# Idle products ahead of the first weights and inside them, and two items of the engine orders moved

**Profiler page.** How to read it: one execution, slowest core, us unless ns; L and a number is a source line. 1 busy time by engine, 2 the same in 40 slices (tenths; PEclk the granted TensorE clock), 3 DMA queues, 4 the chain that set the end, 5 groups by cost and what they waited for, 6 DMA issues and landing times.

```text
span 369.4 us, 6660 instructions; the slowest of 8 cores (366.4 to 369.4 us)
## 1 busy us (share of the span) xinstructions
PE 351.2 (95%) x2382; PEld 328.9 (89%) x2382; DVE 248.1 (67%) x665; ACT 228.8 (62%) x454; POOL 159.3 (43%) x131
## 2 busy tenths in 40 slices
PE   6699999999999999999999999999999999989992
PEld 5699988889999999999888999999988898979881
DVE  2998667837478456445453964846787798787865
ACT  2559694646476726442454646454877587998952
POOL 0003448310537717260005305643443529887990
PEclk9698899999999999999999999999889999998998
DMA  7999530342633043303240480132857528993401
GB/s 180 326 332 339 218 114 2 49 182 62 197 114 115 0 152 99 95 3 113 102 128 0 122 242 11 29 129 93 268 173 245 192 77 312 297 355 116 131 13 58
DMA packets 19985, 53.41 MB, mean 145 GB/s; under 512 B 5472, under 2 KB 7520, under 8 KB 19952
## 3 DMA queue, kind: packets, MB, share of 16 engines
q1 hardware_dynamic: 19808, 52.96, 44.6%
q10 hardware_dynamic: 144, 0.03, 0.0%
HBM read 51.64 MB, written 0.56 MB: 141 GB/s over the span
## 4 chain that ended last, share of the span: by engine, by line
PE 81%; DVE 6%; ACT 4%; POOL 3%; DMA 3%; issue 2%; SPq 1%; DVEq 0%; ACTq 0%
PE J L744 55%; PE PV L1157 6%; PE T L1056 6%; PE S L1135 5%; POOL W L647 3%; DMA WVFRAW<-in_w_first 3%; ACT W L642 2%; PE S L744 2%; PE T L744 2%; DVE fl L1690 1%; PE PV L1171 1%; PE PV L744 1%; DVE L L1209 1%; PE PV L1428 1%; PE S L1413 0%
## 5 line engine op out<-in xcount | busy, mean ns | idle before, releaser
L647 POOL TENSOR_TENSOR W<-WRAW,W 128x1024 fp32r<-128x1024 f32 x45 | 108.1, 2419 | 136.8 <-ACT W L642 136.4
L744 PE MATMUL J<-W,hT 128*128 128x256 f32 x744 | 98.4, 288 | 2.0 <-POOL W L647 1.1
L744 PE MATMUL J<-hT,W 128*128 128x512 f32 (+3 forms) x512 | 98.6, 348 | 0.0
L744 PEld LDWEIGHTS J<-W,hT 128*128 128x128 f32 x744 | 92.9, 194 | 2.9 <-DVE W L647 1.0
L744 PEld LDWEIGHTS J<-hT,W 128*128 128x128 f32 x512 | 85.2, 190 | 7.2
L642 ACT ACTIVATE W<-WRAW 128x1024 fp32r<-128x1024 f32 x48 | 49.3, 1053 | 4.2 <-DMA WRAW<-in_w_in 4.0
L1061 ACT ACTIVATE PT<-T 128x512 fp32r<-128x512 f32 (+2 forms) x56 | 24.5, 484 | 19.6 <-PE T L1056 16.8
L1177 ACT ACTIVATE L<-L,negm 128x640 f32<-128x640 f32 (+2 forms) x24 | 23.3, 970 | 20.8 <-DVE negm L1209 20.7
L1065 DVE TENSOR_TENSOR PT<-T,PT 128x512 fp32r<-128x512 f32 (+2 forms) x56 | 28.7, 548 | 3.0 <-ACT PT L1061 2.8
L647 POOL TENSOR_TENSOR WR<-WRRAW,WR 128x1024 fp32r<-128x1024 f32 x11 | 26.1, 2395 | 10.1 <-ACT WR L642 10.1
L1135 PE MATMUL S<-KX,QX 128*128 128x512 f32 (+2 forms) x96 | 23.7, 355 | 0.0
(11 more groups left out here) (205 smaller groups left out, 590.5 us busy)
## 6 DMA issues: line engine op xcount, KB each, us to landing
WRAW<-in_w_in SPq DMA_DIRECT2D x48, 512.0 KB, 5.5
WRRAW<-in_w_out SPq DMA_DIRECT2D x16, 512.0 KB, 7.3
xt<-in_xt SPq DMA_DIRECT2D x8, 512.0 KB, 11.8
XN<-in_x_rows SPq DMA_DIRECT2D x8, 512.0 KB, 11.5
BIAS_B<-cum_forget SPq DMA_DIRECT2D x8, 512.0 KB, 6.6
HK<-in_ext_bias SPq DMA_DIRECT2D x8, 192.0 KB, 3.8
WVFRAW<-in_w_first SPq DMA_DIRECT2D x4, 264.0 KB, 9.6
X<-in_x_rows SPq DMA_DIRECT2D x2, 512.0 KB, 5.5
```

The costliest lines, as they stand in the source:

```text
L647: eng.tensor_tensor(parts[LO], raw, parts[HI].bitcast(F32), ALU.subtract)\
L744: mm = nc.tensor.matmul(products, lhsT, rhs, start=(m == 0), stop=(m == per - 1))
```

**Timings so far.**

| what | value |
|---|---|
| time, median of 3 runs | 373.87 us (373.21 to 392.46) |
| profiled execution, its time | 371.17 us |
| profiled execution, span of the slowest core | 369.4 us (core 2) |
| spans of cores 0 to 7 | 368.4, 366.9, 369.4, 367.9, 367.0, 367.9, 366.4, 368.1 us |
| mean granted TensorE clock of cores 0 to 7 | 0.968, 0.972, 0.965, 0.969, 0.970, 0.968, 0.980, 0.971 |

**Reference program.**

```python
def layer_ab(x, norm_g, w_in, rel_bias, f_bias, w_out):
    h = rms_norm(x, norm_g)
    proj = h @ w_in
    qa, ka, va, qb, kb, vb, f_logit, gate = split_cols(
        proj, [W_A, W_A, W_A, W_B, W_B, W_B, N_HEADS_B, W_A + W_B])
    ya = chunked_relbias_attention(...)
    yb = forgetting_attention(...)
    y = jnp.concatenate([ya.reshape(b, s, W_A), yb.reshape(b, s, W_B)], axis=-1)
    return x + (y * jax.nn.silu(gate)) @ w_out
```

**Modification.** More idle products ahead of the first group (31 instead of 20), 6 more between the first and the second quarter of the first group; in VectorE's order `rows.2.2` moves behind `probs.2.0 gated.1.5`, and in GpSimd's order `short` moves behind `lo.3.1 lo.4.0 lo.4.1`.

```diff
-IDLE_MATMULS = 20
+IDLE_MATMULS = 31
+FILL_MATMULS = 6
...
-K.2.2 K.2.3 rows.2.2 probs.2.0 gated.1.5 added.2.0 G.2.1 probs.2.1 gated.2.0 added.2.1 rows.2.3 gated.2.1 rows.2.4
+K.2.2 K.2.3 probs.2.0 gated.1.5 rows.2.2 added.2.0 G.2.1 probs.2.1 gated.2.0 added.2.1 rows.2.3 gated.2.1 rows.2.4
...
-zeros lo.1.0 lo.1.1 lo.2.0 fold lo.2.1 ones lo.3.0 pack short lo.3.1 lo.4.0 lo.4.1 lo.5.0 lo.5.1 lo.6.0 lo.6.1 lo.7.0
+zeros lo.1.0 lo.1.1 lo.2.0 fold lo.2.1 ones lo.3.0 pack lo.3.1 lo.4.0 lo.4.1 short lo.5.0 lo.5.1 lo.6.0 lo.6.1 lo.7.0
...
                 if gr.first and block == 0:
+                    if m == 2 * len(terms):
+                        for n in range(FILL_MATMULS):
+                            nc.tensor.matmul(S[0][:], IDLE[:, 0:P], IDLE[:], start=True, stop=True)
                     if m % (2 * len(terms)) == 0:
                         pe.wait_ge(s_first_lo, k // 2 + 1)
```

**Estimate beforehand.** TensorE was taken to bound the kernel, busy 95% of the span and 81% of the chain of waits. Sum: 373.87 - 1.7 - 0.5 = 371.7 us, with 369.8 to 373.5 in 8 of 10 cases.

**After the run.** Run time stayed within half a per cent, down by 0.44%.

| | before | after |
|---|---|---|
| median time, 21 runs each | 372.58 us | 371.05 us |
| ratio of the comparable runs | | 0.9956, 95% interval 0.9937 to 0.9974 |
| span of the slowest core in the profiled execution | 369.4 us | 368.5 us (core 2) |
| median span of die 0, die 1 | 368.2, 367.4 us | 367.7, 364.8 us |
| median granted clock of die 0, die 1 | 0.969, 0.970 | 0.957, 0.985 |

The ratio leaves out executions in which one die was over 1% behind the other at a lower clock or the time was over 1.5% above the fastest, 10 of the 21 of after (where die 0 is always behind); the plain medians give 0.9959.

What follows compares the result with a forecast made beforehand.

Steps and rivals of the forecast that it cites:

- the sum: Whole kernel: 373.87 - 1.7 (clock kept up at the start) - 0.5 (moved row maxima) = 371.7 us.
- Longer idle and fill products keep the clock up at the start: Start, core 2: eleven more idle products end near 10.4 us, pause shrinks to 1.2 us, six fill products cover most of the next gap.
- Worth 1.7 us on the slowest core: Start, core 2: 66 products took 10.20 us against 8.48 on core 6, whose clock stayed up; 1.7 us to gain.
- The stretch at 0.81 is not changed: Early part of the kernel: the stretch at granted clock 0.81 holds until 40.6 us and is expected unchanged.
- strongest way to the other side: Start: idle products overrun early data on some cores, and added activity brings the 0.81 stretch forward 10 us, costing 1.9 us; 375.5 us.
- Its other half: Start: the idle products overrun the data on cores where it comes early, such as core 6; no separate size given.
- Nothing behind the start swallows the lead: After the start: nothing on VectorE or in transfers swallows the 1.7 us; core 6 kept its lead, ending 3.0 us before core 2.
- Moving the packing gives nothing, since the split behind it waited for ScalarE: GpSimd's order: moving the short tile's packing gains nothing, as the split behind it waited for ScalarE, not for GpSimd.
- The moved maxima take away 0.51 us of waiting: At 211.98 us: gating and transposed weights ahead of the row maxima remove a 0.51 us wait of TensorE.

**Why the prediction came out right in time, and where its steps missed.**

The prediction was 371.7 us, the measured time 371.05, inside the range, and the ratio 0.9956 (0.9937 to 0.9974) is a small gain as forecast. The number owes something to luck: the sum took 2.2 us off 373.87 us, the median of three runs, and the median of 21 is 372.58, so the gain was 1.5 to 1.6 us and not 2.2. The steps behind the number held in part.

1. *Longer idle and fill products keep the clock up at the start.* Right: the half clock that held until 18 us (on seven of the eight cores) is 1.00 now, on every core that was profiled.
2. *Worth 1.7 us on the slowest core.* Too large. The group behind the first 72 products starts 0.75 us earlier on core 2 and 0.96 us in the mean of the cores; the first key product, at 46 us, 0.8 us in the mean (1.0 on die 0, 0.6 on die 1). The 1.7 us were the difference between two cores whose data came at different times; with the clock up, core 2 waited 0.78 us for a later quarter of the weights instead.
3. *The stretch at 0.81 is not changed.* Wrong. It began 3 to 4 us earlier on die 0 (at 20 us instead of 23 on core 2). On die 0 a second one came from 70 to 85 us, and a third of some 15 us from 314 us on cores 2 and 3 and from 322 us on cores 0 and 1; the prediction had neither. The early start was its strongest way to the other side, 10 us earlier at a cost of 1.9 us, which is 0.19 of the length. That price is too high: 48 products of one group took 6.67 us at 0.81 and 5.96 at full clock, 12% longer, which is 0.11 of the length, 1.6 us for 15 us. The part from 67 to 85 us shows the same 1.6 us: 17.3 to 17.4 us on die 0 against 15.7 on die 1. The 375.5 us given for that case do not follow from its terms either, as 373.87 and 1.9 are 375.8. Its other half, idle products that overrun the data, came in small: five cores started the real products without a wait, and the second quarter's products began 0.4 us later in the mean, less than the clock gave.
4. *Nothing behind the start swallows the lead.* Right only where the chip grants 0.81 from 20 to 42 us. There TensorE is the slow side, and the change without the moved packing measured 0.9959 (0.9941 to 0.9977). On two chips with full clock in that stretch the products alone measured 0.9998 (0.9982 to 1.0014) and 0.9996 (0.9973 to 1.0020): TensorE came earlier to the transposes of the row statistics and waited there 1.10 and 1.64 us in the mean of the cores, against 0.2 to 0.6 us and 1.07 us in kernels with the old start on the same chips.
5. *Moving the packing gives nothing, since the split behind it waited for ScalarE.* Wrong, and this was a misread row: I looked at the split of the next block of weights (at 70.9 us, after 7.1 us of idling) and not at what the moved work stood in front of. That was the split lo.3.1, which slid beside VectorE's scan. The scan took 4.09 us instead of 2.50. With the packing moved alone the kernel took 0.9967 and 0.9971 of the time of before on two chips, 1.4 us of mean span. With the packing moved and the split held beside the scan by one wait, on a third chip, it took 1.0007 (0.9988 to 1.0026), and 0.6 and 0.6 us of waiting were back on TensorE. And where a core came late to the scan with the packing at its old place, the scan took 2.45 to 2.49 us and the waits were gone (three cores of two kernels), so it is the meeting of the two instructions and not the place of the packing that counts.
6. *The moved maxima take away 0.51 us of waiting.* That wait went, and another of 0.33 us for the gate came in its place. On five of eight cores 0.1 us is left of it; on the other three TensorE then waited for the maxima, which come later now. On core 2, the slowest, the stretch from 210 to 226 us (from the second window's first product with the one packed half tile to the first with the other) grew from 16.01 to 16.37 us. The 0.5 us of the sum are nothing or less.

So the sum came near by luck: it began 1.3 us too high and took off some 0.7 us too much (1.7 and 0.5, where 0.8 to 1.0 and nothing can be traced). The gain of 1.4 us that it missed did not reach the slowest core, as a cost of 1.6 us on die 0, which it missed too, stood against it.

**The main cause of the measured gain.** In the profiled executions, on a chip that grants 0.81 from 20 to 42 us, the gain of the slowest core comes from the longer idle and fill products: the cores of die 0 start the group behind the first 72 products 1.3 us earlier in the mean, the first product at 69 us 1.0 us earlier, and the one at 86 us 0.8 us earlier. The change without the moved packing measured the same ratio on such a chip (0.9959) as the whole one (0.9956), and the maxima add nothing. The products alone were not timed on such a chip, and some 0.5 us of the 1.5 have no place in this account: the slowest core of the profiled execution gained 0.9 us of span. The moved packing's 1.4 us reached die 1, whose median span fell by 2.6 us, and not die 0, where TensorE ran at 0.81 through the place where its pause had been (55 products in 8 us against 63 on die 1), which cost 1.6 us. On chips that grant full clock it is the other way round: only the moved packing gains on the slowest core (0.9967, 0.9971), and the whole change measured 0.9999 (0.9980 to 1.0017), with a mean span 0.9 us shorter. There TensorE's lead ended in a wait of 1.4 to 2.6 us, and in the one execution profiled, the slowest of twelve, three cores fell to half clock (12 products in 2.90 us instead of 1.57). That this is what holds the slowest core back in the other executions is not shown.

**What stays open.** The stretch at 0.81 from 70 to 85 us came with the whole change and not with the packing put back, on chips that grant 0.81 early. The moved packing alone was not run on such a chip, so it isn't shown whether the closed pause is enough for it or the products ahead are needed too. Nor is it shown why the first stretch began earlier: the idle products, or the real ones at full clock. One core before kept full clock through the whole start, and its stretch began at 22.9 us like that of the others, so real products at full clock on one core are not enough. Nor is it shown what the third stretch on die 0 hangs on. Die 1 after also had no dip at 240 to 280 us (core 4: 1.00, before 0.96), which is part of its 2.6 us and has no cause here. Nor is it shown what, beside the length of a wait, decides whether the clock falls to 0.50.

The Trainium skill, SBUF — State Buffer, section Who interferes with whom, says that a VectorE instruction with two SBUF inputs contends with a GpSimd instruction that reads SBUF, and that whichever starts first holds the shared ports for its whole length. The traces agree, in both orders: scan 4.09 us behind the split, split 4.43 us behind the scan, 2.28 us for a scan that nothing held, and a memset of 0.53 us untouched.

The Trainium skill, TensorE: Matmul & The Clock Gate, section Seeing it yourself, tells of a current limit that takes a whole die to 13/16 of the clock and holds it while the load lasts. The level (0.81) and the die as its unit (70 to 85 us on cores 0 to 3, not on 4 to 7) agree with the traces. The duration does not: the first stretch ended near 42 us with TensorE busy all of 40 to 44 (core 2), and on two of three chips it did not come at all.

**What to carry to other kernels.**

When an item of one engine's order is moved, look at what stood behind it and at what runs on the other engines at that time; a two-input operation of VectorE and a GpSimd operation that reads, side by side, end about where the sum of their times puts them (the scan's 2.28 and the split's 2.40 us ended 4.5 us after the first of them began), and the profile books the wait as a longer instruction and not as idle time. A lead won at the start is worth only what the next stage can take: ask what TensorE waits for next at full clock, and whether the clock may be lost again in that wait. A wait taken away in front of one product can come back in front of a later one: follow the stretch to a point where nothing waits before counting it. A gain of half a per cent that hangs on the granted clock has to be timed on more than one chip, and by the dies and not only by the slowest core. Price a stretch at a lower clock from rows at either clock, not from the ratio of the clocks.

**What the runs showed of the hardware that was not expected.**

- Kernels that start as the one before does have a stretch at 0.81 from 23 to 42 us on all profiled cores of one chip and 1.00 there on two others; the kernel before took 371.58 us (median) on the one and 369.07 and 369.71 on the others.
- A granted clock of 0.81 made the same 48 products (128x264) 12% longer (6.67 us against 5.96), and let 55 products through where 63 went at full clock.
- VectorE and GpSimd wait for each other by whole instructions and in turns: with the split held behind the scan's start, the scan took 2.28 us, the split 4.43 (its own 2.40 and the rest of the scan), and the addition behind the scan 3.23 (its own 1.21 and the rest of the split). A scan that began while a cast was under way, with the split next, took 5.14 us. A subtraction of 64 elements per partition took 2.37 us instead of 0.21.
- A wait of 2.60 us in the middle of the kernel, behind a stretch in which TensorE was busy 2.93 of 4 us, went with a clock of 0.50 for 6.9 us, from 44.8 us on. Waits of 2.45 and 3.24 us at the same place, in other kernels, cost no clock, and one of 1.88 us did.
